# GpSimd normalises the middle 256 columns at the end; a further place for a query unit, the NSA query turns and VectorE's orders moved

### What does this kernel compute?

```python
def reference(x, w_in, ..., w_up, w_down, ln2_g, ln2_b):
    h = x                                                  # (1, 1024, 1024) float32
    mix = hybrid_mixer(h, ...)                             # compressed, selected and window attention, and a second window attention
    h = layer_norm(alpha * h + mix, ln1_g, ln1_b)
    ff = jnp.square(jax.nn.relu(h @ w_up)) @ w_down        # 1024 -> 4096 -> 1024
    return layer_norm(alpha * h + ff, ln2_g, ln2_b)

def hybrid_mixer(u, w_in, ...):
    q_a, kc, vc, ks, vs, kw, vw, g_a, q_b, k_b, v_b, gate_a, gate_b = jnp.split(u @ w_in, split_offsets(), axis=-1)
    ...
    k_cmp = gelu(blocks of kc @ w1k) @ w2k                 # and v_cmp likewise
    ...
    merged = jax.nn.sigmoid(gate_a) * y_a + jax.nn.sigmoid(gate_b) * y_b
    return merged @ w_out

def layer_norm(x, g, b):
    mu = jnp.mean(x, -1, keepdims=True)
    var = jnp.mean(jnp.square(x - mu), -1, keepdims=True)
    return (x - mu) * lax.rsqrt(var + LN_EPS) * g + b
```

### What does the change do?

The change has four parts.

- A further place, at 155 KB, takes `q0` alone. So `q0` waits for the split input (`xl_ready`) and no longer for `kv2`, and `q1`, `q2`, `q3` move to the places that `kv2`, `kv3` and `kb` leave; `q3` waited for `v0` before. The two compression units that come next follow `v0` and `v1`.
- In the input stage ScalarE and VectorE split `q0` to `q3` and place the block copies, values and keys in another order. The NSA queries are turned on TensorE ahead of piece 7 of the hidden layer, where it was piece 2, and both halves of their scaling and splitting come after `cmp_w1_2`, where it was before it. GpSimd copies the own tokens (`xoh`, `xol`) after `q1`.
- In the list schedule the low parts of the first two outputs (`o_low` 0 and 1) are put back by 3 us of its model time.
- At the end GpSimd normalises columns 512 to 767 in four operations with a semaphore between each two; VectorE does the other 768 columns in `centre` and `shift`. The store of the middle part, still issued second, waits for GpSimd.

```diff
--- before.py
+++ after.py
@@ -56,6 +56,7 @@
 HT = HALF // P
 QUARTER = HALF // 2
 QT = QUARTER // P
+POOL_PART = 1
 SUM_PARTS = [slice(0, HALF), slice(HALF, HALF + QUARTER), slice(HALF + QUARTER, D_MODEL)]
 HALVES = [slice(0, HALF), slice(HALF, D_MODEL)]
 QUARTERS = [slice(q, q + QUARTER) for q in range(0, D_MODEL, QUARTER)]
@@ -103,7 +104,8 @@
 LAST = len(UNITS) - 1
 QUERIES_AT = 194
 WINDOW_KEYS_AT, TURNS_AT = 147, 77
-RAW_RING = ([(3 + 8 * i, 0, LAST) for i in range(5)] + [(67, INPUT_READ + 6, LAST), (WINDOW_KEYS_AT, U["out0"], LAST)]
+TOKENS_AT = 155
+RAW_RING = ([(3 + 8 * i, 0, LAST) for i in range(5)] + [(TOKENS_AT, U["q0"], U["q0"])] + [(67, INPUT_READ + 6, LAST), (WINDOW_KEYS_AT, U["out0"], LAST)]
             + [(107, U["out1"], LAST), (115, U["out2"], LAST), (QUERIES_AT, U["out3"], LAST)]
             + [(TURNS_AT + 16 * i, U["up3"], LAST) for i in range(2)] + [(177, U["up3"], LAST)])
 HI_RING = ([(43 + 8 * i, 0, LAST, 0) for i in range(3)] + [(186 + 8 * i, 0, U["q3"], 0) for i in range(2)]
@@ -203,7 +205,7 @@
                "dve": ("out", "o_low", "gelu_cube", "gelu_end", "cmp_low", "kw_low", "low", "sums", "maxima", "ks_low",
                        "split_low"), "pool": ("scale",)}
     eager = {"split_high": -0.3, "split_low": -0.3, "piece": -0.1, "branch_b": -0.1, "branch_a": -0.1,
-             "project_kw": -0.2, "project_ks": -0.2}
+             "project_kw": -0.2, "project_ks": -0.2, ("o_low", 0): -3.0, ("o_low", 1): -3.0}
     engine_of = {kind: engine for engine, kinds in engines.items() for kind in kinds}
 
     def handover(producer, engine):
@@ -273,7 +275,7 @@
                 need = needs(kind, n) if n < len(work[kind]) else None
                 if need is not None and all(len(ends[k]) >= count for k, count in need.items()):
                     start = max([free[engine]] + [ends[k][count - 1] + handover(k, engine) for k, count in need.items() if count > 0])
-                    ready.append((start - eager.get(kind, 0.0), rank, engine, kind, n, start))
+                    ready.append((start - eager.get((kind, n), eager.get(kind, 0.0)), rank, engine, kind, n, start))
         _, _, engine, kind, n, start = min(ready)
         free[engine] = start + work[kind][n]
         ends[kind].append(free[engine])
@@ -500,6 +502,8 @@
     stats_ready = sem("stats_ready")
     var_ready = sem("var_ready")
     std_ready = sem("std_ready")
+    pool_step = sem("pool_step")
+    pool_shifted = sem("pool_shifted")
     exp_warm = sem("exp_warm")
     sqrt_warm = sem("sqrt_warm")
     rstd_ready = sem("rstd_ready")
@@ -618,6 +622,8 @@
             if RAW_BEFORE[n] is not None:
 
                 sp.wait_ge(unit_done, RAW_BEFORE[n] + 1)
+            elif RAW_RING[RAW_SLOT[n]][0] == TOKENS_AT:
+                sp.wait_ge(xl_ready, len(X_PARTS))
             elif RAW_RING[RAW_SLOT[n]][0] == WINDOW_KEYS_AT:
                 sp.wait_ge(scores_done, len(PARTS))
             elif RAW_RING[RAW_SLOT[n]][0] == QUERIES_AT:
@@ -654,7 +660,10 @@
             load_unit(n)
 
         for part, cols in enumerate(SUM_PARTS):
-            sp.wait_ge(shifted, len(QUARTERS) + part + 1)
+            if part == POOL_PART:
+                sp.wait_ge(pool_shifted, 1)
+            else:
+                sp.wait_ge(shifted, len(QUARTERS) + (1 if part == 0 else 2))
             sp.dma_start(out[:, cols], final[:, cols]).then_inc(stored, 16)
         sp.wait_ge(stored, 16 * len(SUM_PARTS))
 
@@ -695,8 +704,7 @@
 
 
         pool.wait_ge(xl_ready, len(X_PARTS))
-        pool.wait_ge(unit_done, U["q2"] + 1)
-        pool.wait_ge(q_turned, 2)
+        pool.wait_ge(unit_done, U["q1"] + 1)
         pool.tensor_copy(xoh[:, :, :], xh[:, :, OWN:SEQ]).then_inc(own_copied, 1)
         pool.tensor_copy(xol[:, :, :], xl[:, :, OWN:SEQ]).then_inc(own_copied, 1)
 
@@ -723,6 +731,20 @@
         for _, n in ORDER["pool"]:
             scale(*PARTS[n])
 
+        def normalise(n, dst, cols):
+            pool.wait_ge(ln_in[n], 32)
+            pool.wait_ge(var_ready, n + 1)
+            pool.tensor_scalar(dst[:, cols], dst[:, cols], mean_var[:, n, 0:1], None, ALU.subtract).then_inc(pool_step, 1)
+            pool.wait_ge(pool_step, 1)
+            pool.tensor_tensor(dst[:, cols], dst[:, cols], ln_row(2 * n, cols), ALU.mult).then_inc(pool_step, 1)
+            pool.wait_ge(rstd_ready, n + 1)
+            pool.wait_ge(pool_step, 2)
+            pool.tensor_scalar(dst[:, cols], dst[:, cols], rstd[:, n, 1:2], None, ALU.mult).then_inc(pool_step, 1)
+            pool.wait_ge(pool_step, 3)
+            pool.tensor_tensor(dst[:, cols], dst[:, cols], ln_row(2 * n + 1, cols), ALU.add).then_inc(pool_shifted, 1)
+
+        normalise(1, final, SUM_PARTS[POOL_PART])
+
 
     @block.scalar
     def _(act):
@@ -780,13 +802,14 @@
                 split(U["kv0"] + k // 2)
             act.wait_ge(x_loaded[part], 16)
             act.activation(xh[:, k, cols], x_raw[:, k, cols], ACT.Copy).then_inc(xh_ready, 1)
-        for name in ("kb", "v0", "v1", "q0"):
+        for name in ("kb", "v0", "v1"):
             split(U[name])
         act.wait_ge(unit_done, U["kb"] + 1)
         keys_high("swa", KB_BANK)
+        values_high(0)
+        split(U["q0"])
+        blocks_high(0)
         split(U["q1"])
-        values_high(0)
-        blocks_high(0)
         values_high(1)
         split(U["q2"])
         act.wait_ge(v_done, GATED_GROUP + 1)
@@ -794,7 +817,6 @@
         values_high(GATED_GROUP)
         act.wait_ge(vt_done, 1)
         act.activation(vt_rows[:, :], ps[:, VT_BANK, 0:TURNED_TOKENS], ACT.Copy).then_inc(vt_copied, 1)
-        blocks_high(1)
         for group in range(GATED_GROUP + 1, len(VALUES)):
             values_high(group)
 
@@ -803,13 +825,13 @@
             act.activation(q_rows[side][:, :], ps[:, Q_BANK[side], :], ACT.Copy).then_inc(q_copied[side], 1)
 
         split(U["q3"])
+        act.wait_ge(unit_done, U["q0"] + 1)
+        blocks_high(1)
         query_rows(0)
         split(U["cmp_w1_0"])
         queries_high("swa")
-        split_half(U["cmp_w1_1"], 0)
+        split(U["cmp_w1_1"])
         query_rows(1)
-        split_half(U["cmp_w1_1"], 1)
-        queries_high("nsa")
 
 
         def hidden_out():
@@ -911,6 +933,8 @@
                 compressed_high()
             else:
                 split_half(*BESIDE[n])
+                if n == 1:
+                    queries_high("nsa")
         act.wait_ge(exp_warm, 1)
         act.activation(warm[:, :], eps[:, :], ACT.Sqrt).then_inc(sqrt_warm, 1)
         for name in ("out2", "out3"):
@@ -1037,25 +1061,25 @@
                 split(U["kv0"] + k // 2)
             dve.wait_ge(xh_ready, part + 1)
             dve.tensor_tensor(xl[:, k, cols], x_raw[:, k, cols], xh[:, k, cols], ALU.subtract).then_inc(xl_ready, 1)
-        for name in ("kb", "v0", "v1", "q0"):
+        for name in ("kb", "v0", "v1"):
             split(U[name])
         dve.wait_ge(unit_done, U["kb"])
         blocks(0)
-        keys_low("swa", KB_BANK, (0, 1))
-        split(U["q1"])
         values_low(0)
+        split(U["q0"])
         blocks(1, (0, 1))
         values_low(1)
-        split(U["q2"])
+        split(U["q1"])
         blocks(1, (2, 3))
         values_low(GATED_GROUP)
+        split(U["q2"])
         blocks_low(0)
-        keys_low("swa", KB_BANK, (2, 3))
+        keys_low("swa", KB_BANK)
         for group in range(GATED_GROUP + 1, len(VALUES)):
-            if group == len(VALUES) - 1:
-                blocks_low(1)
             values_low(group)
 
+        split(U["q3"])
+        blocks_low(1)
         dve.wait_ge(sinks_in, 16)
         dve.tensor_scalar(sink_neg[:, :], sink_row[:, :], -1.0, None, ALU.mult).then_inc(sink_neg_ready, 1)
         dve.wait_ge(query_in, 16)
@@ -1069,11 +1093,9 @@
         cmp_gates = gate[:, :].rearrange("p (h b) -> p h b", b=BRANCHES)[:, :, 0]
         dve.tensor_scalar(cmp_gates, cmp_gates, seen[:, :], None, ALU.mult).then_inc(gate_fixed, 1)
 
-        split(U["q3"])
         split(U["cmp_w1_0"])
         queries_low("swa")
         split(U["cmp_w1_1"])
-        queries_low("nsa")
 
         def gelu_cube():
             dve.wait_ge(hidden_copied, 1)
@@ -1176,6 +1198,8 @@
                 compressed_low()
             else:
                 split_half(*BESIDE[n])
+                if n == 1:
+                    queries_low("nsa")
 
         halves = [slice(half * HALF, (half + 1) * HALF) for half in range(2)]
 
@@ -1291,12 +1315,10 @@
             keep_sums(half)
         moments(1, final, len(UNITS), final)
         centre(1, final, SUM_PARTS[0])
-        centre(1, final, SUM_PARTS[1])
         one_over_deviation(1)
+        centre(1, final, SUM_PARTS[2])
         shift(1, final, SUM_PARTS[0], len(QUARTERS) + 1)
-        centre(1, final, SUM_PARTS[2])
-        shift(1, final, SUM_PARTS[1], len(QUARTERS) + 2)
-        shift(1, final, SUM_PARTS[2], len(QUARTERS) + 3)
+        shift(1, final, SUM_PARTS[2], len(QUARTERS) + 2)
 
 
     @block.tensor
@@ -1528,7 +1550,7 @@
```

(2 more changed lines are left out.)

### Where does the old version spend its time?

The page is one execution under the profiler, slowest core; times in us unless marked ns, Lnnn a source line. Parts: engine busy times, 40 slices in busy tenths (PEclk is TensorE's granted clock), DMA queues, the critical chain, the costliest instruction groups (busy, mean ns, idle before and its releaser), DMA issues.

```text
span 299.9 us, 4165 instructions; the slowest of 8 cores (296.5 to 299.9 us)
## 1 busy us (share of the span) xinstructions
PE 284.0 (95%) x1469; PEld 235.6 (79%) x1469; DVE 253.5 (85%) x386; ACT 216.2 (72%) x331; POOL 46.0 (15%) x55
## 2 busy tenths in 40 slices
PE   5999999998799999999999999989999999999990
PEld 1688999988798887688887876757888888888880
DVE  2676699978986889999996999888899879779595
ACT  3764774479678598989799997517998879878630
POOL 1002008004011410892354000000000000000000
PEclk9799999999999999999999999999999999999998
DMA  6999760499774068404746999999999999999101
GB/s 147 329 323 271 252 197 0 153 314 302 228 267 140 0 251 310 143 0 142 264 155 210 272 318 349 335 337 331 352 332 324 299 345 333 339 335 374 76 2 70
DMA packets 15237, 71.37 MB, mean 238 GB/s; under 512 B 1456, under 2 KB 1728, under 8 KB 8816
## 3 DMA queue, kind: packets, MB, share of 16 engines
q1 hardware_dynamic: 14912, 70.36, 71.4%
q0 software_dynamic: 304, 0.74, 0.9%
HBM read 70.57 MB, written 0.52 MB: 237 GB/s over the span
## 4 chain that ended last, share of the span: by engine, by line
PE 82%; DVE 11%; ACT 2%; DMA 2%; issue 2%; POOL 1%; DVEq 0%; SPq 0%; ACTq 0%
PE ps L1308 57%; PE ps L1356 8%; PE ps L1512 3%; PE ps L1499 3%; PE ps L1484 2%; PE ps L1639 2%; DVE w_lo L986 2%; DMA x_raw<-x_t 2%; DVE pt_lo L1135 2%; DVE p_wc L1119 2%; PE ps L1696 1%; PE ps L1718 1%; DVE k_slc L994 1%; PE ps L1475 1%; ACT k_slc L749 1%
## 5 line engine op out<-in xcount | busy, mean ns | idle before, releaser
L986 DVE TENSOR_TENSOR w_lo<-w_raw,w_hi 128x1024 fp32r<-128x1024 f32 (+3 forms) x126 | 138.3, 1149 | 10.4 <-ACT w_hi L742 10.0
L742 ACT ACTIVATE w_hi<-w_raw 128x1024 fp32r<-128x1024 f32 (+3 forms) x126 | 117.3, 984 | 16.5 <-DMA w_raw<-w_q 5.3
L1308 PE MATMUL ps<-w_hi,turned_hi 128*128 128x512 f32 (+1 forms) x68 | 26.5, 390 | 0.0
L1308 PE MATMUL ps<-w_hi,u_hi 128*128 128x512 f32 (+1 forms) x68 | 25.8, 379 | 0.0
L1308 PE MATMUL ps<-w_hi,turned_lo 128*128 128x512 f32 (+1 forms) x68 | 25.7, 378 | 0.0
L1308 PE MATMUL ps<-w_lo,turned_hi 128*128 128x512 f32 (+1 forms) x68 | 25.7, 377 | 0.0
L1308 PE MATMUL ps<-w_hi,u_lo 128*128 128x512 f32 (+1 forms) x68 | 25.6, 377 | 0.0
L1308 PE MATMUL ps<-w_lo,u_hi 128*128 128x512 f32 (+1 forms) x68 | 25.6, 377 | 0.0
L1135 DVE TENSOR_TENSOR pt_lo<-ps,pt_hi 128x512 fp32r<-128x512 f32 (+1 forms) x32 | 21.2, 684 | 2.8 <-ACT pt_hi L850 2.6
L850 ACT ACTIVATE pt_hi<-ps 128x512 fp32r<-128x512 f32 (+1 forms) x32 | 18.1, 595 | 1.9 <-PE ps L1499 1.7
L1308 PE MATMUL ps<-w_hi,xh 128*128 128x256 f32 (+3 forms) x56 | 18.6, 333 | 0.0
(11 more groups left out here) (205 smaller groups left out, 649.7 us busy)
## 6 DMA issues: line engine op xcount, KB each, us to landing
w_raw<-w_up SPq DMA_DIRECT2D x16, 1024.0 KB, 20.8
w_raw<-w_down SPq DMA_DIRECT2D x16, 1024.0 KB, 22.7
w_raw<-w_gate SPq DMA_DIRECT2D x8, 1024.0 KB, 7.1
w_raw<-w_q SPq DMA_DIRECT2D x4, 1024.0 KB, 6.6
w_raw<-w_cmp_w SPq DMA_DIRECT2D x4, 1024.0 KB, 8.8
w_raw<-w_branch SPq DMA_DIRECT2D x4, 1024.0 KB, 5.6
w_raw<-w_out SPq DMA_DIRECT2D x4, 1024.0 KB, 14.4
x_raw<-x_t SPq DMA_DIRECT2D x5, 512.0 KB, 10.9
```

Source lines behind the costliest of these rows:

```text
L742: act.activation(hi_of(n)[:, tiles], unit(w_raw, RAW_SLOT, n)[:, tiles], ACT.Copy).then_inc(w_hi_ready, 1)
L986: dve.tensor_tensor(lo_of(n)[:, tiles], unit(w_raw, RAW_SLOT, n)[:, tiles], hi_of(n)[:, tiles], ALU.subtract).then_inc(w_lo_ready, 1)
L1308: done = pe.matmul(to, stat, moving[columns], start=first and n == 0, stop=last and n == 2)
```

### How fast was the old version?

| | |
|---|---|
| median of 3 runs (lowest, highest) | 300.86 us (299.58, 301.44) |
| the profiled execution's own time | 301.69 us |
| its span, slowest core (core 2) | 299.9 us |
| spans of the 8 cores | 296.5 to 299.9 us |
| mean granted TensorE clock of the cores | 0.989 to 0.996 |
| busy share: PE, VectorE, ScalarE, GpSimd | 95%, 85%, 72%, 15% |
| chain that ended last: PE, VectorE, ScalarE | 82%, 11%, 2% |

### Faster or slower?

Change in run time: +4.1%.

| | before | after |
|---|---|---|
| median | 300.81 us | 313.08 us |
| ratio to before, 95% interval | | 1.041 (1.036 to 1.045) |
| span of the profiled execution | 299.9 us | 311.3 us (its own time 313.28 us) |
| spans of the 8 cores | 296.5 to 299.9 us | 307.8 to 311.3 us |
| mean granted TensorE clock of the cores | 0.989 to 0.996 | 0.972 to 0.982 |

What follows compares the result with a forecast made beforehand. After the input stage a chain of TensorE and VectorE was taken to run to the end, where GpSimd sets it. 300.86 - 1.3 (input stage) - 0.1 (tail) - 0.1 (put-back) = 299.4 us, range 297.6 to 301.3.

Steps and rivals of the forecast that it cites:

- The step that failed: Attention: putting back the two low parts gives VectorE 0.7 us of room and takes it later, 0.1 us gained.
- The slow side that I named: GpSimd's tensor-by-tensor operations take about twice 0.73 us, tail grows 1.5 us, input stage gives nothing: about 302.3 us.
- the wait that reappears there: Input stage: ScalarE still scales and VectorE splits NSA queries (1.22 us and more) ahead of cmp_w1_3, a shorter wait.
- the step on the moved turn: Input stage: NSA turn and split go behind cmp_w1_2; 1.3 us gained of a 2.4 us ceiling.
- an earlier load of q3 can't shorten that: Input stage: TensorE works without a pause until the last query unit ends near 68.1 us; the loss comes after.

### Why was the prediction wrong?

I forecast 299.4 us with a range of 297.6 to 301.3 us, and 0.07 for slower by over 1%. The kernel went from 300.81 to 313.08 us.

**The main cause is the put-back of two low parts of 0.4 us each in the list schedule, priced in the prediction at 0.1 us gained.** Alone on the kernel before it costs 10.9 us (299.88 to 310.79 us), and the whole change without it takes 301.17 us. The step that failed counted the put-back as 0.7 us of VectorE's work done somewhat later, and asked neither how much later nor who waits for it. The schedule takes as an item's start the time at which its engine comes free, or its operands if those are later, and adds the 3 us to the value by which it picks the next item. An item whose operands are ready always has the start "now", so it loses, again and again, to whatever can start within 3 us. VectorE is 85% busy over the span and had such work until the last weight split. Both low parts went from places 48 and 54 of VectorE's 132 items to 129 and 130. The third and fourth, which may not pass them, went from 104 and 130 to 131 and 132. This follows from the code in the diff and could have been worked out before the run.

**Why a late 0.4 us costs 10.9 us.** The first swa branch product reads the first low part. From the last weighing of values to the turn of the merged result it took 8.6 us before (173.65 to 182.25 us) and 19.3 us in the whole change (172.68 to 191.99 us), 10.7 us more. That stretch holds a wait of 7.47 us, while VectorE does the last output and four splits (4.84 us) first. It holds 1.85 us because nine products after the wait ran at the granted clock of 0.50 (3.92 in place of 2.07 us), and 1.39 us for two branch products that stood among the weighing before. These last two products are moved and cost nothing by that alone, as they are missing ahead of the stretch. A longer stretch, which holds them in both kernels, runs from the second 48 products of the hidden layer (83.61 us before) to the same turn. It took 98.6 to 98.7 us on every core before and 108.3 to 109.8 us with the put-back alone. Of the 9.6 to 11.2 us more, the wait is 7.47 us on every core, the lower clock 1.5 to 2.9 us (36 products in 9.96 to 11.33 us, not 8.4 us), and the new order of the rest 0.1 to 0.9 us. With the low parts moved forward in VectorE's order alone, two of them gave 306.51 us and three 303.28 us: the wait, and the low clock after it, are what costs.

**The tail: the mechanism was right, the size was not.** I said that GpSimd would set the end, and took 0.73 us for each of its four operations, the mean of a 128x256 multiplication by two scalars in attention. On every core they took 1.41, 0.98, 0.92 and 0.72 us, 4.03 us in place of 2.9, and the gaps ahead of the second to fourth some 0.35 us more. GpSimd ended 4.6 us after the statistics; VectorE had ended 3.2 us after them. GpSimd's part alone costs 1.6 us (301.50 against 299.88 us), where I had 0.1 us gained. The slow side that I named had this size, 1.5 us, but by luck: it doubled the operations of two tensors, and these took 0.98 and 0.72 us; the longest was the first, a subtraction of one scalar. VectorE needs 0.4 to 0.5 us for each of two fused operations on the same 256 columns, and GpSimd four unfused ones. The Trainium skill, "GPSIMD Engine Reference", section "4.1 Engine selection", puts elementwise work with two tensor inputs on VectorE, since GpSimd is about 2 times slower; the rows agree, with 0.98 and 0.72 us for GpSimd's two against 0.42 us for VectorE's sum of 128x256 in the same tail.

**The input stage: the gain is real, but not where I had it.** I expected 1.3 us from moving the NSA query turn and split behind the third compression unit, less the wait that reappears there. The input stage alone gives nothing (0.9988, interval 0.9972 to 1.0005). With the turn and the split back in their old place and the rest of the new stage kept, the kernel is 1.5 us faster than before (298.66 against 300.18 us). So the step on the moved turn had the wrong sign, and the step "an earlier load of q3 can't shorten that" was wrong in its conclusion. Before, the slowest core's TensorE waited 1.12 us for ScalarE's copy of the query rows and 1.59 us for VectorE's split of the weights. With the new loads and orders the first wait is gone and the second is 1.05 us; the loads and the orders were not tried apart. With the later turn the one wait is 1.74 us, and TensorE stands idle for 0.7 to 1.3 us more than with the turn in its old place, on every core. On some cores the clock falls after it: the 24 products took 4.5 to 4.6 us, against 3.1 us at full clock, on 8 of 40 cores in five profiles, and the slowest core sets the time. How much of the loss is the clock was not measured by itself; in the profile of the input stage alone no core had it.

The three parts add up: 10.9 + 1.6 - 0.1 = 12.4 us alone, 12.3 us together.

### What carries over to other kernels?

Before you price a changed weight in a greedy schedule, work out the order that it gives: a penalty on a ready item of a busy engine is no delay of that length but puts the item behind all else, and takes the items that follow it in turn along. Price a late operation by the chain that reads it, not by its own duration: 0.4 us of VectorE held TensorE for 7.5 us and cost 1.5 to 2.9 us of clock on top. Look at a wait on every core, as one that costs the clock on one core of five can still set the time of all eight. Take an engine's rate from the same operation in the same surroundings, count the operations that fusion saved on the engine that gives the work away, and compare the end of the last engine, not the relief of the first.

### What did the runs show of the hardware?

- A wait need not be long for TensorE's clock to fall, and the same wait does not lower it on every core. After a wait of 7.47 us the 36 products behind it took 9.96 to 11.33 us in place of 8.4 us on all cores of two kernels, and the granted clock was 0.50 where it was read. After one of 1.77 us two of eight cores fell to 0.50 (12 products in 4.64 us on one of them) and six did not (3.0 us). After the wait of 1.74 us in the input stage 8 of 40 cores fell (0.79 over 76 to 84 us on two of them). After one of 0.41 us none of eight did.
- GpSimd's subtraction of one scalar from 128x256 took 1.41 us as the first operation of the tail, while VectorE was at work beside it, and its multiplication by one scalar 0.92 us as the third, on all cores of two kernels. Which of place, operation and neighbour makes the difference was not tried.
